# Signalling every second row sum and every fourth diagonal in an expert-gather pipeline

## What was changed

TensorE adds one to `s_vused` after every second row sum in place of each; `USED` gives the count at which a given row sum is certainly done. ScalarE adds one to `s_DG` after the fourth, eighth, twelfth and sixteenth diagonal of a group; `DIAGONAL` gives that count. All that wait on the two semaphores wait for the new counts. VectorE's dot loses its wait for the signal of the dot before it; each dot still gives its own signal.

```diff
+        SUMMED = [16 * n + k for n in range(NG) for k in range(16) if n < NG - 1 or k not in TAIL]
+        USED = {r: p // 2 + 1 for p, r in enumerate(SUMMED)}
+        DIAGONAL = {r: r // 4 + 1 for r in range(16 * NG)}
...
                 if 16 * n + k >= RING:
-                    pool.wait_ge(s_vused, 16 * n + k + 1 - RING)
+                    pool.wait_ge(s_vused, USED[16 * n + k - RING])
                 gather(v_rows, IDS[n % 4], k, RING + k % RING)
...
                     if n and k % 4 == 0:
-                        act.wait_ge(s_vused, 16 * (n - 1) + k + 4)
-                    A(DG[:, k, :w], own[:, :], ACT.Copy, scale=AV[n % 2][:, k:k + 1]).then_inc(s_DG, 1)
+                        act.wait_ge(s_vused, USED[16 * (n - 1) + k + 3])
+                    ins = A(DG[:, k, :w], own[:, :], ACT.Copy, scale=AV[n % 2][:, k:k + 1])
+                    if k % 4 == 3:
+                        ins.then_inc(s_DG, 1)
...
                     if m >= 4:
 
-                        dve.wait_ge(s_vused, 16 * (m - 3))
+                        dve.wait_ge(s_vused, USED[16 * (m - 3) - 1])
...
                 if n >= 2:
-                    dve.wait_ge(s_DG, 16 * (n - 2) + 8 * half + 8)
+                    dve.wait_ge(s_DG, DIAGONAL[16 * (n - 2) + 8 * half + 7])
...
                     dve.wait_ge(s_ld[slot], 16 * (2 * n + k // RING + 1))
-                    if 16 * n + k:
-
-                        dve.wait_ge(s_dots, 16 * n + k)
                     stt(ring[:, slot, :], ring[:, slot, :], 1.0, x_row, ALU.mult, ALU.mult,
...
-                pe.wait_ge(s_DG, 16 * n + k + 1)
+                pe.wait_ge(s_DG, DIAGONAL[16 * n + k])
...
-                ins.then_inc(s_vused, 1)
+                if SUMMED.index(16 * n + k) % 2:
+                    ins.then_inc(s_vused, 1)
```

More of the change, by code:

```diff
@@ L1164, in fin @@
                 l, i = ENDS[n]
-                dve.wait_ge(s_vused, 16 * n + 16 - (len(TAIL) if n == NG - 1 else 0))
+                dve.wait_ge(s_vused, USED[16 * n + (14 if n == NG - 1 else 15)])
                 tt(hx[:NT[i], i, :], hx[:NT[i], i, :], bank[:NT[i], 6:8, :].rearrange("p b n -> p (b n)"), ALU.add).then_inc(s_fin, 1)
```

## The program it belongs to

```python
ids = jnp.take_along_axis(cand_id..., pick, axis=-1)
g = jax.nn.softmax(best, axis=-1)
def chunk(args):
    xc, ic, gc = args
    u_sel = u[ic]
    v_sel = v[ic]
    act = jax.nn.gelu(jnp.einsum('cd,ced->ce', xc, u_sel), approximate=False) * gc
    return jnp.einsum('ce,ced->cd', act, v_sel)
```

## The kernel as it stood

| | |
|---|---|
| time, median of 3 runs | 1683.81 us (1673.71 to 1688.43) |
| profiled execution: time, span | 1682.86 us, 1681.1 us |
| TensorE busy (PE) | 1404.2 us, 84% |
| GpSimd busy (POOL) | 1095.9 us, 65% |
| VectorE busy (DVE) | 1066.9 us, 63% |
| ScalarE busy (ACT) | 411.2 us, 24% |
| DMA | 628.90 MB, mean 374 GB/s |
| indirect gathers' share of 16 DMA engines | 84.7% |
| chain that ended last | PE 42%, DMA 19%, DVE 13%, POOL 12%, issue 10% |

### One profiled run, no edit

One profiled execution on the slowest core, in us unless ns is written; L12 is line 12 of the kernel. 1 busy time (PEld: TensorE's weight loads), 2 busy tenths in 40 slices (PEclk: granted clock), 3 DMA queues, 4 the chain that ended last, 5 costly groups with the idle time before them and its releaser, 6 DMA issues.

```text
span 1681.1 us, 15189 instructions
## 1 busy us (share of the span) xinstructions
PE 1404.2 (84%) x4334; PEld 664.9 (40%) x4334; DVE 1066.9 (63%) x2780; ACT 411.2 (24%) x971; POOL 1095.9 (65%) x1079
## 2 busy tenths in 40 slices
PE   7989989999876689889897689779998687777776
PEld 3445533356422146333463245334564232222222
DVE  5679586674567574785646675787546676656643
ACT  2233232232222232341222222332222211111111
POOL 1038757677766666777766666677777666666664
PEclk9999989999999899999999999989999999998999
DMA  8279989999999999999999999999999999999998
GB/s 307 66 244 371 405 322 364 383 386 404 406 409 409 394 352 405 407 390 402 406 402 407 409 409 403 407 367 360 405 404 409 409 407 368 364 368 367 384 381 302
DMA packets 192130, 628.90 MB, mean 374 GB/s; under 512 B 19448, under 2 KB 23328, under 8 KB 192048
## 3 DMA queue, kind: packets, MB, share of 16 engines
q0 software_dynamic: 152064, 553.72, 84.7%
q1 hardware_dynamic: 39984, 74.22, 12.1%
HBM read 626.81 MB, written 1.05 MB: 373 GB/s over the span
## 4 chain that ended last, share of the span: by engine, by line
PE 42%; DMA 19%; DVE 13%; POOL 12%; issue 10%; another core or an unknown queue 3%; ACT 1%; SPq 0%; POOLq 0%; DVEq 0%
PE banks L1562 26%; POOL arena L515 12%; DMA arena<-in_peer_v_dram,ids 11%; DMA arena<-in_peer_u_dram,ids 8%; DVE arena L1184 6%; PE banks L1430 4%; PE banks L1261 3%; PE banks L1398 2%; PE banks L1209 1%; PE banks L1488 1%; PE banks L1368 1%; PE banks L1400 1%; PE banks L1474 1%; PE banks L1421 0%
## 5 line engine op out<-in xcount | busy, mean ns | idle before, releaser
L1562 PE MATMUL banks<-arena,diagonals 128*128 128x512 f32 (+1 forms) x2096 | 1019.1, 623 | 212.0 <-DMA arena<-in_peer_v_dram,ids 88.3
L515 POOL DMA_INDIRECT arena<-in_peer_v_dram,ids x528 | 549.7, 1041 | 299.2 <-issue 138.8
L515 POOL DMA_INDIRECT arena<-in_peer_u_dram,ids x528 | 541.7, 1026 | 274.1 <-issue 154.0
L1562 PEld LDWEIGHTS banks<-arena,diagonals 128*128 128x128 f32 (+1 forms) x2096 | 379.0, 194 | 766.9 <-issue 699.0
L1184 DVE SCALAR_TENSOR_TENSOR arena<-arena,banks 128x1024 f32<-128x1024 f32 x260 | 316.8, 1219 | 210.8 <-DMA arena<-in_peer_u_dram,ids 130.3
L1184 DVE SCALAR_TENSOR_TENSOR arena<-arena,x_rows 128x1024 f32<-128x1024 f32 x268 | 327.2, 1221 | 172.3 <-DMA arena<-in_peer_u_dram,ids 145.5
L788 ACT ACTIVATE diagonals<-ident,activations 128x128 f32<-128x128 f32 x512 | 156.4, 388 | 285.8 <-DVE activations L1161 110.4
L1430 PEld LDWEIGHTS banks<-x_norm_T,weight_blocks 128*128 128x128 f32 x960 | 121.1, 195 | 31.2 <-issue 28.8
L1430 PE MATMUL banks<-x_norm_T,weight_blocks 128*128 128x128 f32 (+1 forms) x960 | 122.7, 282 | 2.9 <-ACT heads_T L659 1.8
L770 ACT ACTIVATE gelu<-dots 128x8 f32<-128x8 f32 x66 | 13.7, 208 | 394.2 <-DVE arena L1184 229.0
L1398 PE MATMUL banks<-weight_blocks,heads_T 128*128 128x512 f32 x128 | 62.1, 601 | 0.2 <-PE banks L1398 0.2
(11 more groups left out here) (242 smaller groups left out, 904.2 us busy)
## 6 DMA issues: line engine op xcount, KB each, us to landing
weight_blocks<-in_peer_w_q_dram SPq DMA_DIRECT2D x64, 512.0 KB
arena<-in_peer_u_dram,ids POOLq DMA_INDIRECT x528
arena<-in_peer_v_dram,ids POOLq DMA_INDIRECT x528
weight_blocks<-in_a_w_o_dram SPq DMA_DIRECT2D x16, 512.0 KB
weight_blocks<-in_b_w_q_dram SPq DMA_DIRECT2D x16, 512.0 KB
weight_blocks<-in_b_w_o_dram SPq DMA_DIRECT2D x16, 512.0 KB
arena<-in_a_w_in_dram SPq DMA_DIRECT2D x6, 1024.0 KB, 13.8
weight_blocks<-in_kv_w_dram SPq DMA_DIRECT2D x8, 512.0 KB
```

Source lines behind the costliest of these rows:

```text
L515: pool.indirect_dma_start(out=ring[:, slot, :], out_offset=None, in_=table, in_offset=bass.IndirectOffsetOnAxis(ap=ids[:, k:k + 1], axis=0 ...
L1562: ins = mm(bank[:w, 6 + m, :], DG[:, k, :w], ring[:, slot, 512 * m:512 * m + 512], start=first, stop=k == (14 if n == NG - 1 else 15) and ...
```

## A guess before measuring

The prediction took DMA transfers to set the pace where the change acts. From 1684 us it took 4 for the dropped wait, added 3 where rings ran low and 2 at the end: 1685 us, range 1668 to 1705 us.

## Timing with the edit

New time over old: 1.0058, so slower.

The changed kernel takes 1694.49 us (median of 28 runs, 1683.87 to 1704.67), the kernel before 1684.38 us (median of 28 runs, 1673.58 to 1698.77). The ratio is 1.0058 with a 95% interval of 1.0041 to 1.0076: slower by 0.6%, or 9.8 us (0.0058 x 1684.38). A profiled execution is one draw from a spread of some 20 us; the one of after took 1688.06 us with a span of 1686.3 us, 5.2 us more than the span of before.

What follows compares the result with a forecast made beforehand.

Steps and rivals of the forecast that it cites:

- within 1%: The forecast case that the whole kernel's time changes by at most 1% either way, chance 0.70.
- a signal one row sum late leaves the DMA engines busy: With most of sixteen ring slots full of transfers under way, late signals keep DMA busy; freed pairs issue at 1.24 us a gather.
- late V gathers: Half the V gathers wait up to 2.56 us longer; counted 3 us where rings ran low, 2 us at the end.
- steady stretch: Between 700 and 1000 us, DMA engines full at 404 GB/s; a step takes 2.56 us, with no signal time visible.
- the way to the slower side: GpSimd, 0.08 us slack a step, can't regain late pairs' cost: 1715 us; slower by over 1% had chance 0.17.
- 53 us: On the slower side, a fifth of GpSimd's 103 waits for row sums keeps its 2.56 us, less some absorbed.
- the dropped wait: VectorE's dot waited for the dot before it in only 3 places; dropping that saves at most 3.9 us.
- Later diagonals: First row sum of each four waits for three more diagonals, 0.92 us; 41 waits bound it at 38 us.

## Looking back

### Why the forecast of the time held and two of its steps did not

The main cause of the 0.6% is that GpSimd, by which every gather goes, is delayed by two parts of the change, either of which costs time alone. With only its wait for the slots that V gathers fill rounded up to pairs of row sums, the kernel took 1691.64 us against 1683.07 us, ratio 1.0050 (1.0019 to 1.0081). With only the wait of a dot (VectorE's product of a gathered U slot and the token rows) for the dot before it dropped, it took 1691.98 us against 1682.58 us, ratio 1.0044 (1.0017 to 1.0071). The whole change has 1.0058 (1.0041 to 1.0076).

- The forecast was 1685 us in a range of 1668 to 1705 us, with "within 1%" the likeliest. The time, 1694.49 us, lies in the range and within 1%. The change was forecast at +1 us and measured at 9.8 us. That the time held is owed to the width of the range: two terms of the sum were off the same way, one of them in sign.
- The prediction took it that a signal one row sum late leaves the DMA engines busy, and put late V gathers at 3 us where the rings had run low and 2 us at the end. The mechanism was named; the term was too small. The wait rounded up to pairs alone cost 0.50%, that is 8.4 us (0.0050 x 1683.07, interval 3.2 to 13.6 us), against 5 us. Rounded up to fours, the kernel took 1720.55 us, 2.27% more. At the end nothing is seen: from the 505th of the 528 V gathers to the end of the span passed 61.3 us before and 60.7 us in pairs.
- The size came from a steady stretch in which TensorE does nothing but row sums and a step, one U and one V gather, takes 2.56 us. There lateness is free: from the 385th to the 513th V gather passed 363.1 us before, 361.2 us in pairs and 362.0 us in fours. It is lost where TensorE has projections and other work between row sums. There, with the whole change, GpSimd waited for the second sum of a pair, 3.91 us at one place. It then needs 1.24 us for each gather, while by the steady step the DMA engines could take one every 1.28 us (2.56 / 2, an estimate), so it can hardly catch up. This last step is argued from these paces; no run tests it alone.
- As the way to the slower side, at 1715 us, the prediction gave that GpSimd, with only 0.08 us of slack in a step, can't regain what late pairs cost it. This fits the runs; its price was too high for pairs and near what fours cost (1720.55 us). By its own 53 us the time would have been 1738 us (1685 + 53); the other 23 us were called absorbed, with no row for them.
- The prediction took the dropped wait to save at most 3.9 us, as a dot waited for the dot before it in only 3 places. This step failed in sign: dropped alone, the wait cost 7.4 us (0.0044 x 1682.58, interval 2.9 to 11.9 us). The 3.9 us count only idle time that the profile puts down to the dot before; the wait also left 0.11 us between dots that follow each other. With that gap, each of 28 gathers that began during a dot with both inputs in SBUF which another followed at most 0.15 us later ended 0.8 to 0.9 us after the first dot. Without the gap, 3 of 13 such gathers were held longer: four dots in a row kept one for 5.17 us, where none took over 2.05 us before. What decides which are held is not shown. All gathers took 1099.4 us of GpSimd in place of 1091.4 us. VectorE gained nothing that can be seen, as its dots wait for the U gathers: that idle time rose from 275.8 us to 330.7 us.
- Where the inputs of the dot lie matters. A dot reads one input from a U slot in SBUF; the other, the token rows, lies in SBUF for 268 dots and in the PSUM banks for 260, in other groups. With the wait dropped only in the 260 dots beside the banks, the ratio was 1.0002 (0.9973 to 1.0031) and no gather took over 2.03 us. With it dropped only in the 268 beside SBUF, the ratio was 1.0025 (1.0002 to 1.0048), the longest gather took 5.47 us, and GpSimd was busy with gathers 19.4 us longer than in the former (1107.1 - 1087.7). The two intervals overlap: the traces tell the two kernels apart, the times do not. That the long gathers are the way by which the dropped wait costs time is thus the likeliest reading, and in part argued.
- The Trainium skill, page "SBUF — State Buffer", section "Who interferes with whom", says that a VectorE instruction with two SBUF inputs contends with a GpSimd instruction that reads SBUF, for a pair of ports that is an exclusive lock. The trace agrees: a gather, which reads its row numbers from SBUF, took up to 5.17 us beside dots with two SBUF inputs, and at most 1.37 us in the kernel before beside dots with one.
- Later diagonals were bounded at 38 us and given nothing in the sum. Signalled even by eight, with nothing else changed, the kernel had 1.0013 (0.9982 to 1.0044). No cost was seen, and up to 0.4% is not excluded; by four alone they were not tried.
- What stays open: the two costs add up to 0.94% by their medians, and the whole change shows 0.58%. With the dot's wait put back into the whole change the ratio was still 1.0050 (1.0021 to 1.0079), so what the dropped wait adds to late pairs is not measured. The intervals allow a plain sum near the low ends, or an overlap, as both delays meet in the same engine; the runs don't tell which.

### What to carry to other kernels

Where one engine issues all transfers at almost the pace of the DMA engines, as here, a coarser signal for freeing buffers can cost more than it saves: price it in the stretches where the consumer is behind, not in the steady one. A wait that looks idle can leave a gap in which another engine gets on; before dropping it, look at what the neighbours do in that gap, here GpSimd's gathers beside VectorE's work on two SBUF inputs. The signals saved on TensorE and ScalarE, engines with idle time, brought nothing that can be seen: with GpSimd's wait in pairs the ratio was 1.0050 with all signals kept, and 1.0050 with them saved.

### What the hardware showed that was not expected

A gather's issue on GpSimd, 0.94 us alone, lasted 5.17 us beside four dots without a gap (1138.33 to 1142.98) and ended 0.8 us after them. With 0.11 us between two dots a gather ended 0.8 us after the first; without that gap most did too, and some were held to the end of the row. A VectorE instruction without a wait on the one before it started at the same time as that one's reading of its accumulator (1139.47 us for both in the trace), where with the wait it started 0.18 us after (1142.24 to 1142.42 us).
